# Expert weights in 16 KB runs, one down bias for all experts, and tiled bias and scatter products in a mixture-of-experts step

**Profiler page.** How to read it: one execution, slowest core, us unless ns; L and a number is a source line. 1 busy time by engine, 2 the same in 40 slices (tenths; PEclk the granted TensorE clock), 3 DMA queues, 4 the chain that set the end, 5 groups by cost and what they waited for, 6 DMA issues and landing times.

```text
span 1440.2 us, 16570 instructions
## 1 busy us (share of the span) xinstructions
PE 1329.6 (92%) x6397; PEld 594.3 (41%) x6397; DVE 453.6 (31%) x1224; ACT 287.6 (20%) x664; POOL 92.2 (6%) x116
## 2 busy tenths in 40 slices
PE   4899995399969999999999999999999999999995
PEld 3688784364443333333333333333333333333331
DVE  2655559883471111211111211112211112111117
ACT  1322245661021101111010211101111011111101
POOL 1000028541010000000000000000000000000000
PEclk9999998599979999999999999999999999999998
DMA  9957699726646999999999999999999999999970
GB/s 305 347 234 281 273 333 312 253 82 219 233 151 272 393 420 405 418 407 404 416 404 419 405 414 407 403 419 404 418 406 403 418 403 419 405 406 417 403 328 30
DMA packets 111514, 499.98 MB, mean 347 GB/s; under 512 B 5979, under 2 KB 25179, under 8 KB 77490
## 3 DMA queue, kind: packets, MB, share of 16 engines
q1 hardware_dynamic: 104902, 483.11, 84.1%
q0 software_dynamic: 4240, 14.92, 3.3%
q10 hardware_dynamic: 2340, 1.54, 0.4%
HBM read 488.60 MB, written 11.28 MB: 347 GB/s over the span
## 4 chain that ended last, share of the span: by engine, by line
PE 80%; DVE 9%; DMA 5%; issue 2%; SPq 2%; ACT 1%; DVEq 0%; ACTq 0%
PE PGU L823 41%; PE PS L823 36%; DMA U<-bc_d 2%; DMA out_new_ssm_sample<-U 2%; DVE XBr L1564 1%; DMA BIG<-in_ada_w 1%; PE PS L858 1%; DVE U L1362 1%; SPq L288 1%; DVE PS L1367 1%; DVE SZr L1579 1%; DVE SZr L1576 1%; SPq L297 1%; ACT U L802 1%; PE PS L1184 1%
## 5 line engine op out<-in xcount | busy, mean ns | idle before, releaser
L823 PE MATMUL PGU<-BIG,SZr 128*64 128x512 f32 (+1 forms) x2112 | 477.9, 593 | 0.3 <-DVE SZr L1427 0.3
L823 PEld LDWEIGHTS PGU<-BIG,SZr 128*64 128x64 f32 (+1 forms) x2112 | 158.2, 139 | 309.6 <-issue 309.6
L823 PE MATMUL PS<-BIG,U 128*64 128x512 f32 (+1 forms) x1088 | 232.2, 574 | 3.6 <-DVE U L1410 3.2
L1575 DVE TENSOR_SCALAR SZr<-PGU 128x512 f32<-128x512 f32 x32 | 22.1, 692 | 621.2 <-PE PGU L823 621.2
L823 PEld LDWEIGHTS PS<-BIG,U 128*64 128x64 f32 x1088 | 77.6, 137 | 150.9 <-issue 150.3
L781 ACT COPY SZr<-PS 64x512 f32<-64x512 f32 x64 | 37.1, 580 | 440.6 <-PE PS L823 440.3
L1564 DVE TENSOR_TENSOR XBr<-XBr,PS 128x512 f32<-128x512 f32 (+1 forms) x96 | 61.4, 679 | 176.8 <-PE PS L823 176.8
L823 PE MATMUL PS<-XBr,U 128*64 128x512 f32 (+1 forms) x460 | 103.8, 563 | 1.3 <-DVE U L1532 1.3
L823 PE MATMUL PS<-SZr,U 128*128 128x512 f32 x200 | 99.1, 618 | 1.6 <-ACT SZr L781 1.6
L823 PE MATMUL PS<-U,BIG 128*128 128x264 f32 (+1 forms) x448 | 94.3, 370 | 0.8 <-ACT SZr L668 0.8
L823 PE MATMUL PGU<-U,BIG 128*128 128x264 f32 x384 | 87.9, 387 | 0.0
(11 more groups left out here) (287 smaller groups left out, 972.6 us busy)
## 6 DMA issues: line engine op xcount, KB each, us to landing
BIG<-in_moe_w_gate_up SPq DMA_DIRECT2D x128, 2048.0 KB, 10.9
BIG<-in_moe_w_down SPq DMA_DIRECT2D x64, 2048.0 KB, 9.8
BIG<-in_ada_w SPq DMA_DIRECT2D x5, 4096.0 KB, 13.8
BIG<-in_ssd_w_in SPq DMA_DIRECT2D x5, 4096.0 KB, 19.9
U<-bc_d SPq DMA_DIRECT2D x8, 1024.0 KB, 7.3
BIG<-in_ssd_w_out SPq DMA_DIRECT2D x2, 4096.0 KB, 14.7
U<-in_state_ssm SPq DMA_DIRECT2D x10, 512.0 KB, 7.4
out_new_ssm_sample<-U POOLq DMA_DIRECT2D x10, 512.0 KB, 5.8
```

The source lines that it names most:

```text
L823: return t_.matmul(out, lhsT, rhs, start=start, stop=stop)
L1575: v.tensor_scalar(gg, flat[:, 0::2], LIMIT, None, ALU.min).then_inc(S["d_g"], 1)
```

**Starting point.**

| | us |
|---|---|
| median of three runs | 1444.05 |
| span of the profiled execution | 1440.2 |
| PE busy | 1329.6 (92%) |
| DVE busy | 453.6 (31%) |
| ACT busy | 287.6 (20%) |
| DMA | 499.98 MB, mean 347 GB/s |

**Task.**

```python
comb = einsum('tk,tke->te', probs, one_hot(idx, N_EXPERTS))      # top 4 of 32
out = zeros_like(t)                                              # (264, 1024)
for e in range(N_EXPERTS):
    gu = t @ moe_w_gate_up[i, e] + moe_b_gate_up[i, e]           # (1024, 2048) weights
    gate = minimum(gu[:, 0::2], 7.0)
    up = clip(gu[:, 1::2], -7.0, 7.0)
    act = (up + 1.0) * (gate * sigmoid(1.702 * gate))
    o = act @ moe_w_down[i, e] + moe_b_down[i, e]                # (1024, 1024) weights
    out = out + comb[:, e:e + 1] * o
```

**Modification.**

- Each weight load gives every partition one contiguous run of 16 KB (before: 8 KB runs for gate/up, 4 KB for down). Row 2p or 4p of the weights lies on partition p, so the transposes ahead of them take every second or every fourth column.
- The gate/up bias table has its two column halves in rows 0 to 31 and 32 to 63, and each product uses 32 rows of TensorE.
- The down bias leaves the loop. After it, the routing weights, transposed once, are multiplied by the down bias table into the banks of the last scatter.
- The sample rows are scattered by four products of 32 columns each, side by side, each with 256 of the 1,024 output columns; DVE adds them with one operation, and three copies put them in place after the loop.

```diff
             def load_gu(e, j):
-                sp.dma_start(BIG[:, 4 * j:4 * j + 4, :].rearrange("p (k h) f -> p k (h f)", k=2),
-                             gu_src(e, j).rearrange("(k p) f -> p k f", p=P)).then_inc(gu_ld[j], 16)
+                sp.dma_start(BIG[:, 4 * j:4 * j + 4, :].rearrange("p r f -> p (r f)"),
+                             gu_src(e, j).rearrange("(p k) f -> p (k f)", p=P)).then_inc(gu_ld[j], 16)
             def load_dn(e, j):
-                sp.dma_start(BIG[:, 16 + 4 * j:20 + 4 * j, :],
-                             dn_src(e, j).rearrange("(k p) f -> p k f", p=P)).then_inc(dn_ld[j], 16)
+                sp.dma_start(BIG[:, 16 + 4 * j:20 + 4 * j, :].rearrange("p r f -> p (r f)"),
+                             dn_src(e, j).rearrange("(p k) f -> p (k f)", p=P)).then_inc(dn_ld[j], 16)
...
+            wait("rt_p", 3)
+            t_.transpose(PS[5][0:96, 0:P], comb.rearrange("p t e -> p (t e)"), ident[:]).then_inc(S["cmbT_ps"], 1)
...
             def turn_rows():
                 for c in range(4):
-                    i = t_.transpose(PS[3][:, P * c:P * c + P], hg[:, P * c:P * c + P], ident[:])
+                    lo = 256 * (c // 2)
+                    i = t_.transpose(PS[3][:, P * c:P * c + P], hg[:, lo + c % 2:lo + 256:2], ident[:])
...
             def scatter(it, t):
                 pe.wait_ge(S["d_add"], it * 3 + (t + 1))
+                if t == 2:
+                    for q in range(4):
+                        i = t_.matmul(PS[6][32 * q:32 * q + 32, 0:256], SwT[:, 2 * P:2 * P + 32],
+                                      osb[:, 256 * q:256 * q + 256], start=True, stop=True, tile_position=(0, 32 * q))
+                    i.then_inc(S["sc_ps"], 1)
+                    return
...
                     for n2 in range(2):
                         for hf in range(2):
-                            mm(PGU[64 * hf:64 * hf + 64, n2, :], bsel[x],
-                               BR[:, 1024 * hf + 512 * n2:1024 * hf + 512 * n2 + 512], True, False)
+                            t_.matmul(PGU[64 * hf:64 * hf + 64, n2, :], bsel[x][NE * n2:NE * n2 + NE, :],
+                                      BR[NE * n2:NE * n2 + NE, 512 * hf:512 * hf + 512], start=True, stop=False,
+                                      tile_position=(NE * n2, 64 * hf))
...
-                        i = t_.transpose(PS[4][:, P * c:P * c + P], aa[:, P * c:P * c + P], ident[:])
+                        i = t_.transpose(PS[4][:, P * c:P * c + P], aa[:, c::4], ident[:])
...
-                    for nh in range(2):
-                        mm(PS[5][64 * nh:64 * nh + 64, :], bsel[x], BD[:, 512 * nh:512 * nh + 512], True, False)
...
+            for nh in range(2):
+                for t in range(3):
+                    rows = slice(NE * t, NE * t + NE)
+                    t_.matmul(last_bank(t, nh), combT[rows, :], BD[rows, 512 * nh:512 * nh + 512],
+                              start=True, stop=False, tile_position=(NE * t, 0))
...
             def adds(it, t):
                 dve.wait_ge(S["sc_ps"], it * 3 + (t + 1))
+                if t == 2:
+                    y = acc[:, 2, 0:256]
+                    v.tensor_tensor(y, y, PS[6][:, 0:256], ALU.add).then_inc(S["d_add"], 1)
+                    return
...
+            for q in range(1, 4):
+                i = v.tensor_copy(acc[0:NS, 2, 256 * q:256 * q + 256], acc[32 * q:32 * q + NS, 2, 0:256])
```

More of the change, by code:

```diff
@@ L164, in build @@
         acc = cut(XBr, 3072, 3072, t=3)
-        BR = XBr[:, 6144:8192]
+        BR = XBr[0:64, 6144:7168]
         h2T = XBr[:, 3072:5184].rearrange("p (k t) -> p k t", k=KT)
-        BD = U[:, 4096:5120]
+        BD = U[0:96, 4096:5120]
+        combT = U[0:96, 5120:5248]
         hg, gg, uu, sg, aa = [SZr[:, 512 * i:512 * i + 512] for i in range(5)]
@@ L171, in build @@
         actT = U[:, 0:512].rearrange("p (c s) -> p c s", c=4)
-        bsel = [U[:, 512:576], U[:, 576:640]]
+        bsel = [U[0:64, 512:576], U[0:64, 576:640]]
         G = [U[:, 2048 + 192 * i:2240 + 192 * i].rearrange("p (t j) -> p t j", t=3) for i in range(2)]
@@ L181, in build @@
         SwT = small(3 * P)
-        eye = SZr[:, 4096:4096 + NE + 1]
+        eye = SZr[0:64, 4096:4096 + NE + 1]
         posx = small(3 * (MAXPASS * NE + 1)).rearrange("p (i t) -> p i t", t=3)
-        comb = small(96).rearrange("p (e t) -> p e t", t=3)
+        comb = small(96).rearrange("p (t e) -> p t e", t=3)
         mask = small(96).rearrange("p (t e) -> p t e", t=3)
@@ L202, in build @@
         PS = [PGU[:, 0, :], PGU[:, 1, :]] + [b[:, :] for b in PSB]
-        names = """ld_x ld_c ld_par ld_hist ld_wdt ld_ab ld_hs ld_D ld_rt ld_n2 ld_bd ld_br ld_fn
+        names = """ld_x ld_c ld_par ld_hist ld_wdt ld_ab ld_hs ld_rt ld_n2 ld_bias ld_fn
         consts_pool consts_dve silu_c cT_ps scT_ok par_ps par_ok hist_ps hist_ok ada_ps ms_ok xn_ok xnT_ps h1_act
@@ L215, in build @@
         wo_ps h2_ok h2T_ps h2T_ok lg_ps rt_m rt_e rt_p rt_k pos_ps np_ok moe_ready ld_half ld_cols
-        gu_used gath_ps sc_ps actT_ps hgT_ps swT_ps dn_used d_bs d_guf d_G d_g d_act d_add d_t d_gw a_actT
+        gu_used gath_ps sc_ps actT_ps hgT_ps swT_ps cmbT_ps cmbT_ok dn_used d_bs d_guf d_G d_g d_act d_add d_t d_gw a_actT
         a_sig a_hg a_hgT a_swT a_o y_done s_out s_y ch_dve ch_act ch_pool""".split()
@@ L264, in small_loads @@
                 sp.dma_start(Dbc[:], io["ssd_D"].rearrange("(o h) -> o h", o=1).to_broadcast([P, HEADS]))\
-                   .then_inc(S["ld_D"], 16)
+                   .then_inc(S["ld_hs"], 16)
             sp.dma_start(XBr[0:1, 3072:4096], io["c_prompt"]).then_inc(S["ld_c"], 16)
@@ L533, in _ @@
             wait("y_ok", 16)
-            g.memset(h2[:, 2, :], 0.0)
-            g.memset(BR, 0.0).then_inc(S["ch_pool"], 1)
+            g.memset(h2[:, 2, :], 0.0).then_inc(S["ch_pool"], 1)
             wait("ch_pool", 3)
-            g.dma_start(BR[0:NE, :], io["moe_b_gate_up"][0]).then_inc(S["ld_br"], 16)
+            bgu = io["moe_b_gate_up"][0].rearrange("e (h n f) -> e n h f", h=2, n=2)
+            for n2 in range(2):
+                g.dma_start(BR[NE * n2:NE * n2 + NE, :].rearrange("e (h f) -> e h f", h=2), bgu[:, n2, :, :])\
+                 .then_inc(S["ld_bias"], 16)
             wait("gn_ps", GROUPS)
@@ L546, in _ @@
             wait("wo_ps", 5)
-            g.tensor_copy(eye[:, 0:NE], ident[:, 0:NE])
-            g.tensor_copy(eye[:, NE:NE + 1], ident[:, 0:1])
+            g.tensor_tensor(eye[:, 0:NE], ident[0:64, 0:NE], ident[0:64, NE:2 * NE], ALU.add)
+            g.tensor_tensor(eye[:, NE:NE + 1], ident[0:64, 0:1], ident[0:64, NE:NE + 1], ALU.add)
             g.memset(osb, 0.0).then_inc(S["pool_set"], 1)
             wait("h2_ok", 4)
-            g.memset(BD, 0.0).then_inc(S["ch_pool"], 1)
             g.dma_start(MB[:, 0, 1, :], io["final_norm_w"].rearrange("(o f) -> o f", o=1).to_broadcast([P, D]))\
              .then_inc(S["ld_fn"], 16)
-            wait("ch_pool", 4)
-            g.dma_start(BD[0:NE, :], io["moe_b_down"][0]).then_inc(S["ld_bd"], 16)
+            for t in range(3):
+                g.dma_start(BD[NE * t:NE * t + NE, :], io["moe_b_down"][0]).then_inc(S["ld_bias"], 16)
             src = bass.AP(tensor=mod_d.tensor, offset=3 * D, ap=[[0, P], [1, D]])
@@ L604, in _ @@
                              bias=m1[:, 0, k, 0:1], scale=m1[:, 1, k, 0:1]).then_inc(S["h1_act"], 1)
-            wait("ld_hs", 32)
+            wait("ld_hs", 48)
             a.activation(hsc[:, 2:3], hsc[:, 1:2], ACT.Exp)
@@ L782, in expert_out @@
                 i.then_inc(S["a_o"], 1)
+            wait("cmbT_ps", 1)
+            a.copy(combT, PS[5][0:96, 0:P]).then_inc(S["cmbT_ok"], 1)
             wait("gath_ps", 1)
@@ L1145, in _ @@
             wait("pool_set", 2)
-            wait("ld_br", 16)
-            wait("ld_bd", 16)
+            wait("ld_bias", 80)
+            wait("cmbT_ok", 1)
             with pe.Fori(0, npass * (NE // 2)) as it:
@@ L1196, in _ @@
                                        actT[:, k % 4, 64 * (k // 4):64 * (k // 4) + 64],
-                                       BIG[:, 16 + k, 512 * nh:512 * nh + 512], False, k == KT - 1)
+                                       BIG[:, 16 + k, 512 * nh:512 * nh + 512], k == 0, k == KT - 1)
                         i.then_inc(S["dn_used"], 1)
@@ L1200, in _ @@
                         scatter(it, 1)
+            pe.wait_ge(S["a_hgT"], npass * NE + 1)
+            pe.wait_ge(S["d_add"], npass * (3 * NE // 2) + 1)
+            for nh in range(2):
+                for t in range(3):
+                    rows = slice(NE * t, NE * t + NE)
+                    t_.matmul(last_bank(t, nh), combT[rows, :], BD[rows, 512 * nh:512 * nh + 512],
+                              start=True, stop=False, tile_position=(NE * t, 0))
             pe.wait_ge(S["a_o"], npass * NE + 1)
             pe.wait_ge(S["a_swT"], npass * (NE // 2) + 1)
-            pe.wait_ge(S["a_hgT"], npass * NE + 1)
-            pe.wait_ge(S["d_add"], npass * (3 * NE // 2) + 1)
```

(24 more changed lines are left out.)

**Estimate beforehand.** The prediction took the loop to become bound by weight loads at 29.8 us per expert, not TensorE at 28. Faster loads 28 us plus lead 18 us, less about 1 us for copies, gave 1398 us, range 1378 to 1420.

**After the run.** New time over old: 0.960, so faster.

The changed kernel takes 1385.61 us (median of 4 runs, 1384.11 to 1386.21) against 1444.47 us before in the same session: 0.960 of it, 95% interval 0.958 to 0.961, or 59 us less. The profiled execution spans 1384.5 us, against 1440.2 us before; these two are 55.7 us apart.

The account below looks back on a forecast made before the run.

Parts of the forecast that it names:

- the faster loads: Expert loop: bound by loads at 29.8 us per expert instead of 30.7, 28 us earlier over 31 loaded experts.
- TensorE saves at most 2.8 us per expert: Expert loop: bias and scatter savings on TensorE together, at most 2.8 us per expert, near 80 us over 32.
- the gate/up bias: Expert loop: its four products run side by side in two row groups, saving 0.95 of 1.9 us per expert.
- the down bias: Expert loop: its products leave the loop, saving 1.1 us per expert on TensorE.
- the sample rows' scatter: Scatter per pair of experts: the sample third, 1.98 us, becomes one quarter of that, saving 0.75 us per expert.
- The loop becomes bound by loads: Expert loop: loads can't follow TensorE's savings, so loads at 29.8 us per expert set the time, not TensorE at 28.
- The loads' lead of 18 us over TensorE: End of the weight stream: it ends near 1396.5 us, TensorE reaches the last second half at 1415; 18 us gained.
- the three copies on DVE behind the loop: Tail after the expert loop: three copies on DVE cost about 1 us, taken off the gain.
- Little is to be had from 16 KB runs: Weight loads: 8 KB and 4 KB runs already stream at one rate; a few GB/s more gives 2 us per GB/s.

**Why the prediction was right, and where its sum was off.**

The forecast was 1398 us, with a range of 1378 to 1420; the kernel took 1385.61 us. Direction and mechanism held: TensorE's work shrinks and the loads become the limit. The gain was 59 us where the sum said 45 (28 for the faster loads, 18 for their lead, less 1 for copies), because two of its terms were mis-sized, the larger one far too small.

**The main cause.** The change shortens TensorE's work so far that the loads of the expert weights become the limit, and at the same time it lets them run faster. Each half needs the other. The kernel before with nothing but the 16 KB runs and their transposes took 1443.88 us against 1443.26 us, no gain, because TensorE set the time. The savings on TensorE with the old runs of 8 and 4 KB gave 1411.15 us, 32 us less. Both give 1385.61 us, 59 us less. With half of the down weights' bytes taken out of the loop the kernel took 1366.20 us: there TensorE alone sets the pace, and the savings would be worth 77 us. In the traces the gain has two parts: an expert's loads take 29.37 us where an expert took 30.70 us, which is 41 us over 31 loaded experts, and TensorE used up 14 us of the lead that the loads have over it. Together that is 55 us, as the two profiled executions differ (55.7 us); the other 3 us of the 59 lie in executions that weren't traced, and no row shows where.

**TensorE saves at most 2.8 us per expert, near 80 us over 32.** Right as a bound: a pair of experts took 61.40 us and takes 56.57 us where no load is waited for, 2.4 us per expert or 77 us over 32. (2.8 times 32 would be 90, not 80.) Busy time overstated two parts, because one group's busy time runs on into the next group's: the gate/up bias was to save 0.95 us per expert, and from the start of its products to the start of the next it went from 1.74 to 1.02 us, which saves 0.7; the down bias was put at 1.1 us, where its products took 0.9 us from their start to the start of the next. One part was undervalued, and for a reason outside TensorE: the sample rows' scatter was put at 0.75 us per expert, and is worth 0.95, since putting it back alone made a pair 1.89 us longer (and the kernel 11 us slower, 1396.82 us). The tiled form also takes one addition off DVE, ahead of a product that TensorE waits for.

**The loop becomes bound by loads.** Right. In the chain of waits DMA went from 5% to 23% of the span; a gate/up load is issued as soon as its buffer is free, and TensorE has to wait until it lands 24.6 us later; and leaving out half of the down weights' bytes made the kernel 19 us faster.

**The loads' lead of 18 us over TensorE is used up too.** Right in kind, too large in size. The first pairs take 56.57 us and the late ones 58.73 us, with TensorE waiting for gate/up loads from about 750 us on, some 11 experts into the loop. In the kernel before the last weights landed near 1396.5 us and TensorE reached the last down weights at 1411.0 us, 14.5 us later; now they land near 1355 us, 0.9 us ahead of TensorE at 1355.9. So the lead gave 14 us. The 18 us were counted to the second half of the down weights, and of that 4 us are left, since it is gate/up loads that TensorE waits for.

**Less 1 us for the three copies on DVE behind the loop.** They cost nothing: they take 0.87 us from 1355.47 us on, just before TensorE begins with the last down weights, and DVE waits 3.0 us for TensorE's results later on. The trace of the kernel after (start us, us):

```profile
1355.47 0.87 DVE L1630 COPY XBr<-XBr 8x256 f32<-8x256 f32 x3 [0.47 <-DVE U L1613]
...
1366.88 1.29 DVE L1641 TENSOR_TENSOR XBr<-PS,U 128x512 f32<-128x512 f32 x2 [3.01 <-PE PS L829]
```

**Little is to be had from 16 KB runs, since 8 KB and 4 KB runs already stream at one rate, 423 GB/s.** This is the step that failed. The 423 GB/s were read from a 5 us stretch in which gate/up weights streamed, and taken for both sizes. The trace of the kernel before had the other rate too: right behind the issue of two down loads at 892.07 us, with the DMA engines busy throughout, it shows 406 GB/s.

```profile
895.00:900.00 5.00, 5.00 (x20) 1.74 (x20) 1.55 (x3) 0.00 (x0) 0.00 (x0) 1.00 1.01 406
```

Over whole experts of a full stream, short runs give 418 GB/s (424, with dips to 406), long ones 428.5: 12.58 MB take 30.12 and 29.37 us. The sum had 29.8 us, from 423 GB/s, so its term for the faster loads was 28 us where 41 were measured. That is 13 us too little, against 4 us too much for the lead and 1 us for copies that cost nothing: 45 + 13 - 4 + 1 = 55. With the short runs put back alone the kernel took 1411.15 us, so the part that the forecast set near zero is worth 25.5 us. The loss grows with the number of runs: with only the gate/up loads put back to 8 KB runs an expert takes 29.67 us, with only the down loads put back to 4 KB runs 29.80 us, which is 0.59 and 0.57 ns for each further run, and 0.59 ns with both put back.

On run length, the Trainium skill, "DMA: Bandwidth & Descriptors" ("Where 436 GB/s comes from"), puts the ceiling of the ports into the core's memory at 435.2 GB/s. The measured rates, 418 to 429 GB/s, lie under it and near it. As an estimate from the runs here: the 768 runs of an expert at 0.58 ns are 0.45 us of its 29.37 us, and 12.58 MB in the remaining 28.92 us are 435 GB/s, which agrees with that ceiling; no run here streamed at it. The same page ("Specifications") names about 358 GB/s as the limit of memory per core, as half of what two cores share. The one core of this program streamed 428 to 429 GB/s, and for it the measurement decides.

Left open: longer runs also change the order in which a load walks through the weights, and no kernel separated that from the number of runs. That the loss per run is alike in the three mixtures (0.57 to 0.59 ns) speaks for the number, but doesn't prove it.

**What to carry to other kernels.**

When a kernel's rate of loads lies within a few per cent of what its DMA can stream, work out both periods before counting a saving: the slower one caps the gain per round, and the lead that the loads have built up is added to it once. Read the achievable rate from a stretch in which the queue is never empty, and over a whole cycle of loads rather than its best 5 us. And change the shape of the loads together with the compute: run length was worth nothing while TensorE was the limit, and 25.5 us once it wasn't.

**What the runs showed of the hardware.**

- In a full stream of loads of 2,048 KB each, splitting the bytes into more and shorter runs cost 0.57 to 0.59 ns for each further run: with every run at 16 KB 428.5 GB/s, with two thirds of the bytes in 8 KB runs 424, with one third in 4 KB runs 422, with both 418.
- Four products that use 32 rows each, in two row groups and two column halves, take 1.02 us from their start to the start of the next, where four products of 128 rows in two column halves took 1.74 us.
- Transposing every second or every fourth column lengthened its weight load from 140 to 206 ns. In the kernel before, with 16 KB runs and these transposes and nothing else changed, the time stayed within 0.12% of where it was.
